# Attention value products issued as two matmuls, one for each column half of the array

## The diff under test

For the prompt, each value product becomes two, one for each pair of heads: 256 moving columns each, the first with its output in partitions 0 to 63 (one column half of the array), the second in partitions 64 to 127. DVE takes the result with two copies in place of one. For the sample, each value product becomes two, one for each group of the pair: 64 weight columns and 32 moving columns each, in the two column halves; the unused half of the results is no longer computed.

```diff
-                mm = pe.matmul(bank[7][0:64, :], lhs, rhs, start=k == 0, stop=k == 2 * (i + 1))
+                for hp in range(2):
+                    mm = pe.matmul(bank[7][64 * hp:64 * hp + 64, 0:256], lhs, rhs[:, 256 * hp:256 * hp + 256],
+                                   start=k == 0, stop=k == 2 * (i + 1))
             mm.then_inc(s["a_pv"], 1)
...
                     dve.wait_ge(s["a_pv"], n + 1)
-                    dve.tensor_copy(q2[64 * (g % 2):64 * (g % 2) + 64, g // 2, :, i * P:(i + 1) * P],
-                                    bank[7][0:64, :].rearrange("p (h q) -> p h q", h=4)).then_inc(s["a_o"], 1)
+                    for hp in range(2):
+                        ins = dve.tensor_copy(q2[64 * (g % 2):64 * (g % 2) + 64, g // 2, 2 * hp:2 * hp + 2, i * P:(i + 1) * P],
+                                              bank[7][64 * hp:64 * hp + 64, 0:256].rearrange("p (h q) -> p h q", h=2))
+                    ins.then_inc(s["a_o"], 1)
...
                 for g2 in range(2):
                     for kt in range(13):
-                        lhs = s_v[:, kt, g2 * P:(g2 + 1) * P] if kt < 12 else vnb[:, g2 * P:(g2 + 1) * P]
-                        rhs = (pts[:, kt * P + 64 * g2:kt * P + 64 * g2 + 64] if kt < 12
-                               else pts_b[0:80, 64 * g2:64 * g2 + 64])
-                        mm = pe.matmul(bank[7][:, 64 * g2:64 * g2 + 64], lhs, rhs, start=kt == 0, stop=kt == 12)
+                        for par in range(2):
+                            r, d0, q0 = slice(64 * par, 64 * par + 64), g2 * P + 64 * par, 64 * g2 + 32 * par
+                            lhs = s_v[:, kt, d0:d0 + 64] if kt < 12 else vnb[:, d0:d0 + 64]
+                            rhs = pts[:, kt * P + q0:kt * P + q0 + 32] if kt < 12 else pts_b[0:80, q0:q0 + 32]
+                            mm = pe.matmul(bank[7][r, q0:q0 + 32], lhs, rhs, start=kt == 0, stop=kt == 12)
                 mm.then_inc(s["s_pv"], 1)
```

## The computation

```python
def nsa_core(q, qpos, gates, kc, vc, c_end, sel, wkv, wpos, bias_table):
    ...
    o_cmp = jnp.einsum('bgptc,bcgd->btgpd', p_cmp, vc.astype(jnp.float32))
    ...
    o_slc = jnp.einsum('bgptnl,bgtnld->btgpd', p.reshape(s.shape), v_sel.astype(jnp.float32))
    ...
    o_win = jnp.einsum('bgpts,bsgd->btgpd', p_win, wkv[:, :, 1].astype(jnp.float32))
    g = gates.astype(jnp.float32)[..., None]
    return g[:, :, 0] * o_cmp + g[:, :, 1] * o_slc + g[:, :, 2] * o_win
```

## Baseline

| What | Value |
| --- | --- |
| Median of 3 runs | 2935.24 us (2934.35 to 2937.56) |
| Span of the profiled execution | 2937.2 us, 46998 instructions |
| PE busy | 2899.7 us (99%) |
| PEld busy | 2753.5 us (94%) |
| DVE busy | 1474.7 us (50%) |
| ACT busy | 1005.8 us (34%) |
| Chain that ended last, PE's share | 96% (L1385 2%, L1214 1%) |
| Prompt's attention on PE, values of the units | L1214, first start 1372.0 us, last 1551.8 us |
| Sample's values on PE | L1385, first start 1568.8 us, last 1753.5 us |
| One weight load, 128 columns (L1385) | median 192 ns |
| One weight load, 64 columns (L1332) | median 136 ns |

### One profiled run, no edit

One profiled execution on the slowest core, in us unless ns is written; L12 is line 12 of the kernel. 1 busy time (PEld: TensorE's weight loads), 2 busy tenths in 40 slices (PEclk: granted clock), 3 DMA queues, 4 the chain that ended last, 5 costly groups with the idle time before them and its releaser, 6 DMA issues.

```text
span 2937.2 us, 46998 instructions
## 1 busy us (share of the span) xinstructions
PE 2899.7 (99%) x18952; PEld 2753.5 (94%) x18952; DVE 1474.7 (50%) x1844; ACT 1005.8 (34%) x1150; POOL 97.0 (3%) x169
## 2 busy tenths in 40 slices
PE   8999999999999999999999999999999999999999
PEld 5779999999999999998888888889999999999999
DVE  3534444434444444556666667576444434444433
ACT  3433343223232333333332243334433222322322
POOL 2110000000000000110000000011000000000000
PEclk9999999999999999999999997789999999999999
DMA  8364545455455454552336642336555455555454
GB/s 215 100 201 130 156 143 161 135 147 173 143 153 147 132 166 145 198 164 99 107 109 202 210 157 94 108 122 184 145 146 151 129 152 166 151 149 150 128 151 136
DMA packets 637323, 437.49 MB, mean 149 GB/s; under 512 B 20109, under 2 KB 621901, under 8 KB 629661
## 3 DMA queue, kind: packets, MB, share of 16 engines
q1 hardware_dynamic: 634210, 419.13, 47.3%
q0 software_dynamic: 2608, 13.71, 1.4%
q10 hardware_dynamic: 380, 2.93, 0.4%
HBM read 422.33 MB, written 21.65 MB: 151 GB/s over the span
## 4 chain that ended last, share of the span: by engine, by line
PE 96%; DVE 2%; ACT 1%; issue 1%; DMA 0%; ACTq 0%; POOLq 0%; POOL 0%; DVEq 0%
PE bank L419 63%; PE bank L766 12%; PE bank L1764 4%; PE bank L690 2%; PE bank L692 2%; PE bank L691 2%; PE bank L1385 2%; PE bank L1214 1%; PE bank L2220 1%; PE bank L1923 1%; DVE wlo L750 1%; PE bank L1332 1%; PE bank L1180 1%; ACT whi L745 1%; PE bank L1933 1%
## 5 line engine op out<-in xcount | busy, mean ns | idle before, releaser
L324 DVE TENSOR_TENSOR wlo<-wraw,whi 128x2048 fp32r<-128x2048 f32 (+1 forms) x305 | 612.6, 2009 | 509.2 <-ACT whi L320 485.8
L320 ACT ACTIVATE whi<-wraw 128x2048 fp32r<-128x2048 f32 (+1 forms) x305 | 513.1, 1682 | 679.5 <-PE bank L419 679.4
L419 PE MATMUL bank<-xl,whi 128*128 128x320 f32 x2816 | 441.8, 309 | 0.0
L419 PE MATMUL bank<-xh,whi 128*128 128x320 f32 x2816 | 441.8, 309 | 0.0
L419 PE MATMUL bank<-xh,wlo 128*128 128x320 f32 x2816 | 441.6, 309 | 0.0
L419 PEld LDWEIGHTS bank<-xl,whi 128*128 128x128 f32 x2816 | 420.3, 188 | 0.2
L419 PEld LDWEIGHTS bank<-xh,whi 128*128 128x128 f32 x2816 | 420.2, 188 | 0.2
L419 PEld LDWEIGHTS bank<-xh,wlo 128*128 128x128 f32 x2816 | 420.3, 188 | 0.0
L419 PE MATMUL bank<-hl,whi 128*128 128x320 f32 x1408 | 227.3, 309 | 0.0
L419 PE MATMUL bank<-hh,wlo 128*128 128x320 f32 x1408 | 227.3, 309 | 0.0
L419 PE MATMUL bank<-hh,whi 128*128 128x320 f32 x1408 | 227.3, 309 | 0.0
(11 more groups left out here) (338 smaller groups left out, 2868.1 us busy)
## 6 DMA issues: line engine op xcount, KB each, us to landing
wraw<-in_w_ffn_gate_up SPq DMA_DIRECT2D x176, 1024.0 KB, 5.4
wraw<-in_w_ffn_down SPq DMA_DIRECT2D x128, 704.0 KB, 4.5
wraw<-in_w_mix SPq DMA_DIRECT2D x52, 1024.0 KB, 4.9
pages<-in_cache_cmp SPq DMA_DIRECT2D x128, 128.0 KB, 2.0
oraw<-in_w_mix_out SPq DMA_DIRECT2D x32, 512.0 KB, 3.4
k_sel<-in_slc_k SPq DMA_DIRECT2D x64, 128.0 KB, 2.0
s_v<-in_slc_v SPq DMA_DIRECT2D x64, 128.0 KB
o_win_sample<-in_state_win_kv POOLq DMA_DIRECT2D x8, 1008.0 KB, 14.8
```

The lines of the kernel that those rows point to most:

```text
L320: act.activation(whi[:, a % 2, 0:size], wraw[:, a % RAW, 0:size], ACT.Copy).then_inc(s["hi_ready"], 1)
L324: dve.tensor_tensor(wlo[:, a % 2, 0:size], wraw[:, a % RAW, 0:size], whi[:, a % 2, 0:size].bitcast(F32), ALU.subtract).then_inc(s["lo_read ...
L419: mm = pe.matmul(b, w[:, a % 2, c], x[:, kk, :], start=first, stop=end)
```

## A guess before measuring

The prediction took TensorE to bound the whole stretch. Savings of 11.6 us in the prompt and 15.2 us in the sample sum to 26.8 us, giving 2908.4 us, range 2898 to 2930 us.

## On the chip

Change in run time: -1.0%.

The changed kernel takes 2905.9 us (median of 4 runs, 2898.96 to 2910.35), beside 2936.22 us for the kernel before in the same comparison (median of 4 runs, 2934.35 to 2937.56). The ratio is 0.9899, 95% interval 0.9886 to 0.9912: 30.3 us faster by the medians. The profiled execution's span is 2905.3 us. The forecast was 2908.4 us.

The account below looks back on a forecast made before the run.

Parts of the forecast that it names:

- TensorE bounds the stretch: Prompt and sample: TensorE is busy throughout, so time taken from the value products should mostly come off the end.
- Halving the width brings a unit to 1.5 and 2.4 us: Prompt value products: units of 2.86 and 4.62 us fall to about 1.5 and 2.4 us, the halves working side by side.
- The second block's 2.1 us: Prompt, second block: each of four units saves 2.1 us through half-width value products.
- the first block's units save 0.8 us each: Prompt, first block: each of four units saves only 0.8 us, as the projection waits for the high weights' 1.91 us split.
- The second copy on VectorE: Prompt: the second copy of the result costs little, as VectorE (DVE) has room.
- The sample goes at the pace of weight loads, and half loads side by side take half: Sample values: 52 passes at 0.11 us go at load pace; 104 half loads side by side take 2.9 us.
- 3.85 us for a sequence's values, 1.9 us saved: Sample: values fall from 5.75 to 3.85 us per sequence, saving 1.9 us for each of 8, 15.2 us.
- The allowance for starting and draining: Sample values: time allowed at the changes of tiling, taking the forecast from 2.9 to 3.85 us per sequence.
- The sum: Whole kernel: 11.6 us from the prompt and 15.2 us from the sample, 26.8 us saved.
- a term that was 2.9 us too large: Prompt: four units of each block together save 11.6 us.
- one that was 3.6 us too small: Sample: the value products of 8 sequences together save 15.2 us.
- The way to slower: Sample: 104 half loads at 0.11 us, one by one, take 11.4 us per sequence; kernel near 2969 us; chance of slower 0.06.

## Review

### Why the prediction was right, and where one step of it was wrong

**The main cause.** The kernel became 30.3 us faster (2936.22 to 2905.9 us), at least 27.5 us of it in the two stages of the change by the profiles, because the two column halves of the array work side by side. This is shown: with the same passes in the same order, all sent to one half, the kernel took 2937.55 us against 2934.29 us of the kernel before, a ratio of 1.0008 (0.9998 to 1.0019). A prompt unit was back at 2.87 and 4.64 us, the sample's values at 6.18 us for each sequence, against 3.16 us in two halves. The Trainium skill, TensorEngine Tiling (Array Packing), Key Properties, says that different tiles can run weight loads and matmuls in parallel; these two runs agree, with 0.030 us for a pass in two halves and 0.059 us in one.

**"TensorE bounds the stretch, so time taken from the values comes off the end."** Right for the sample, but for one new wait of 0.7 us, and for the prompt's second block. It failed in the prompt's first block, below.

**"Halving the width brings a unit to 1.5 and 2.4 us."** Right in mechanism and nearly in size: 1.59 and 2.52 us. The second block's 2.1 us came as forecast, 4.62 to 2.52 us in each of four units, 8.4 us (the forecast's own 4.62 less 2.4 us would be 2.2).

**The step that failed: "the first block's units save 0.8 us each, since the projection behind them waits for the high weights."** The wait was the wrong one, and this term of 3.2 us too large by about 3 us. The split that runs beside the values is another tile's: in the changed kernel the projection started at 1373.92 us, before that split ended at 1374.40 us. In the trace of before, the weight loads' idle time of 0.81 us was put down to that split, but TensorE's matmuls were at work all that time, so nothing was waited for.

The real limit stood 8 us further on, at the transposes of the next unit: they wait for ScalarE's exponentials and VectorE's scaling, which start when they did before, ScalarE taking up the exponentials only behind that same split. Values and projection became 1.3 us shorter, and TensorE waited 1.02 us for VectorE ahead of the transposes, 3.5 us over three such places. The stretch went from 10.10 us to 9.84 us, and 0.22 us of that were lost again in the transposes. With the scaling cut to an eighth of its columns in the second block, that wait vanished and the stretch was 8.83 us. The second copy on VectorE, put at little, was in the way at one of the three places: the two copies take 0.85 us in place of 0.68 us. Over the whole stage, the prompt gained 8.7 us and not 11.6; it was 10.2 us with one place where the kernel before ran 1.5 us longer at a lower clock, and whether the change removes that place is not shown.

**"The sample goes at the pace of weight loads, and half loads side by side take half."** The pace is not the moving columns': with 64 of them in each half in place of 32, the values took 3.18 us for 3.16. What sets the pace is per pass and per half of the array, as a weight load is; that it is the load itself, and not another cost of a pass, is read from 0.11 us with whole loads and 0.059 us with half loads in one half, and no run varied the load's width otherwise. The Trainium skill, TensorE: Matmul & The Clock Gate, LDWEIGHTS, gives the time of a load as the number of columns divided by 1.2, in ns. By the Trainium skill's figure 128 columns are an estimated 107 ns and 64 an estimated 53 ns; the traces have 111 and 59 ns a pass, so they agree to about a tenth.

**The mis-sized term: 3.85 us for a sequence's values, 1.9 us saved.** The allowance for starting and draining was too large: the values took 3.16 us, and the return to whole columns cost 0.15 us in the projection behind them (3.57 to 3.72 us). The round of a sequence went from 25.85 to 23.40 us, 2.45 us saved, not 1.9. Over eight sequences that would be 19.6 us; 18.8 us were measured, one wait of 0.7 us for the values' own DMA among the difference. With the same half-width passes all in one half, the projection behind them took 3.71 us as well, so these 0.15 us go with the width of the weights and not with the use of both halves. The Trainium skill, TensorEngine Tiling (Array Packing), Key Properties, says that a change of tiling mode drains TensorE; the 0.15 us are in keeping with that, but no run here shows the drain itself.

**The sum.** 8.7 us for the prompt and 18.8 us for the sample are 27.5 us, against 26.8 forecast: a term that was 2.9 us too large and one that was 3.6 us too small nearly cancelled, so that the total came so close is in part luck. The remaining 2.8 us of the measured 30.3 us (1.3 us if the place at the lower clock is counted in) are not shown to belong to the change; the kernel before, measured 19 times more, had a median of 2934.29 us, 1.9 us less than in the first comparison. In the profiled executions about 3 us lie in the gated recurrence behind the attention, which is the same code: 134 us at a granted clock of 0.80 before, 131 us at 0.82 after, 134 us at 0.80 again with the change and 64 moving columns in the sample, and 128 us at 0.84 with the split passes all in one half, which gained nothing.

**The way to slower: a half load costs as much as a whole one, and they go one by one.** Neither held. Even with both parts in one half a pass took 0.059 us and not 0.11, and in two halves 0.030 us.

### What to carry to other kernels

A product with 64 weight columns, or one of which only the two diagonal blocks are used, is worth putting into both column halves in turn, pass by pass: here it brought the sample's value products of one sequence from 5.75 us to 3.16 us. Four loads of a line that was already split told the pace beforehand (0.03 us each). Before a gain on the bottleneck engine is counted, follow the other engines' chain to the next place where the bottleneck will wait for them, which may stand behind another eight microseconds of its own work; and a releaser named beside idle time of the weight loads says nothing while the matmuls are busy.

### What the runs showed of the hardware that was not expected

A pass of 64 weight and 32 moving columns, all in one half, took 59.4 ns (6.18 us for 104), a little more than half of the 110.6 ns (5.75 us for 52) of a pass with 128 weight and 64 moving columns. So cutting passes in two without using the other half costs 0.43 us for each sequence here. In two halves the gain on these was 1.96 times (6.18 by 3.16), closer to two than had been allowed for. With 64 moving columns in each half in place of 32 they took 3.18 us, so at this width the moving columns cost nothing that can be seen.
